# Recurrence of an RWKV layer: the solved blocks placed by ScalarE instead of GpSimd

### What does this kernel compute?

```python
# D_MODEL 1024, SEQ 512; RWKV_HEADS 16, RWKV_HEAD 64
def rwkv7_step(S, inp):
    r_t, dec_t, k_t, v_t, kk_t, a_t = inp
    sa = jnp.einsum('bhij,bhj->bhi', S, -kk_t)
    S = (S * dec_t[:, :, None, :]
         + sa[..., None] * (kk_t * a_t)[:, :, None, :]
         + v_t[..., None] * k_t[:, :, None, :])
    y = jnp.einsum('bhij,bhj->bhi', S, r_t)
    return S, y
...
    seq = (heads_t(r), heads_t(decay), heads_t(k), heads_t(v),
           kk.transpose(1, 0, 2, 3), heads_t(a))
    S0 = jnp.zeros((B, H, N, N), jnp.float32)
    _, y = lax.scan(rwkv7_step, S0, seq)
```

### What does the change do?

The helper `place` takes the copying function as an argument. Step 0's blocks are still placed by GpSimd. Those of the steps 1 to 7 are placed by ScalarE, in step `p - 1`, between its copies of `GX` and its copy of `Q`. GpSimd's loop keeps the addition alone, and its wait for the placed blocks is gone.

```diff
-    def place(self, g, p):
+    def place(self, g, copy, p):
...
         for b in range(4):
             s, o = slice(32 * b, 32 * b + 32), 32 * (b % 2)
-            done(g.tensor_copy(self.Tt[s, :, o:o + 32], turned[s, :, at].rearrange("p t u -> p u t")), "placed")
+            done(copy(self.Tt[s, :, o:o + 32], turned[s, :, at].rearrange("p t u -> p u t")), "placed")
         for b in (0, 2):
             s = slice(32 * b, 32 * b + 32)
-            done(g.tensor_copy(self.Ta[s, :, :], straight[s, :, at].rearrange("p t u -> p u t")), "placed")
+            done(copy(self.Ta[s, :, :], straight[s, :, at].rearrange("p t u -> p u t")), "placed")
...
         wait(g, "out_kept", p + 1)
-        wait(g, "placed", 6 * min(p + 2, KD))
         q = self.Q[:, :, :, :].rearrange("p i e t -> p (i e t)")
         done(g.tensor_tensor(q, q, self.RA[:, 0, p, :], ALU.add), "out_made")
...
                 self.solved_scalar(act, p)
+                if p + 1 < KD:
+                    self.place(act, lambda out, blocks: act.activation(out, blocks, ACT.Copy), p + 1)
                 self.output_scalar(act, p)
...
-        self.place(g, 0)
+        self.place(g, g.tensor_copy, 0)
...
         for p in range(KD):
-            if p + 1 < KD:
-                self.place(g, p + 1)
             self.output_pool(g, p)
```

### Where does the old version spend its time?

The page is one execution under the profiler, slowest core; times in us unless marked ns, Lnnn a source line. Parts: engine busy times, 40 slices in busy tenths (PEclk is TensorE's granted clock), DMA queues, the critical chain, the costliest instruction groups (busy, mean ns, idle before and its releaser), DMA issues.

```text
span 2394.6 us, 35553 instructions
## 1 busy us (share of the span) xinstructions
PE 2330.3 (97%) x13772; PEld 1878.6 (78%) x13772; DVE 1122.4 (47%) x1874; ACT 969.3 (40%) x1671; POOL 1089.4 (45%) x936
## 2 busy tenths in 40 slices
PE   7999999999999999989999999999999999999998
PEld 5777578888867778869878888888887778888887
DVE  5346544113134787553334551642697333651462
ACT  4565653222246573454333231235445533222222
POOL 4443464444532343337525554455345625455444
PEclk9999999999999999999999999999999999999999
DMA  3311012222421210024212232222223212223222
GB/s 132 108 62 60 19 45 97 97 97 97 154 71 44 71 62 20 4 86 144 89 53 88 97 106 97 88 97 80 71 80 115 93 49 88 88 93 117 78 99 71
DMA packets 58478, 197.81 MB, mean 83 GB/s; under 512 B 6752, under 2 KB 11616, under 8 KB 57824
## 3 DMA queue, kind: packets, MB, share of 16 engines
q1 hardware_dynamic: 53712, 188.83, 23.5%
q10 hardware_dynamic: 4624, 7.03, 0.9%
HBM read 193.74 MB, written 2.10 MB: 82 GB/s over the span
## 4 chain that ended last, share of the span: by engine, by line
PE 51%; DVE 4%; ACT 1%; POOL 0%; issue 0%; DVEq 0%; ACTq 0%
PE ps L373 12%; PE ps L375 12%; PE ps L374 12%; PE ps L461 3%; PE ps L460 3%; PE ps L459 3%; DVE ps L3360 3%; PE ps L3178 1%; PE ps L3201 1%; PE ps L3373 1%; PE ps L3375 1%; PE ps L3374 1%; PE ps L3188 0%; PE ps L3435 0%; ACT conv_y L3490 0%; ACT ys_hi L3492 0%
## 5 line engine op out<-in xcount | busy, mean ns | idle before, releaser
L483 POOL TENSOR_TENSOR w_lo<-raw,w_hi 128x512 fp32r<-128x512 f32 x342 | 447.5, 1309 | 890.3 <-ACT w_hi L475 890.3
L373 PE MATMUL ps<-ahead_hi,w_hi 128*128 128x512 f32 x1216 | 479.2, 394 | 1.9 <-issue 1.9
L375 PE MATMUL ps<-ahead_hi,w_lo 128*128 128x512 f32 x1216 | 473.9, 390 | 0.0
L374 PE MATMUL ps<-ahead_lo,w_hi 128*128 128x512 f32 x1216 | 473.7, 390 | 0.0
L484 POOL TENSOR_TENSOR w_lo<-raw,w_hi 128x512 fp32r<-128x512 f32 x342 | 451.6, 1320 | 0.0
L475 ACT ACTIVATE w_hi<-raw 128x1024 fp32r<-128x1024 f32 x342 | 352.9, 1049 | 168.9 <-PE ps L461 90.3
L761 DVE TENSOR_TENSOR x_stream<-x_stream,ps 128x512 f32<-128x512 f32 x79 | 54.4, 688 | 461.2 <-PE ps L375 274.9
L373 PEld LDWEIGHTS ps<-ahead_hi,w_hi 128*128 128x128 f32 x1216 | 228.6, 188 | 52.3 <-issue 4.9
L374 PEld LDWEIGHTS ps<-ahead_lo,w_hi 128*128 128x128 f32 x1216 | 228.8, 188 | 49.6 <-issue 2.4
L375 PEld LDWEIGHTS ps<-ahead_hi,w_lo 128*128 128x128 f32 x1216 | 228.7, 188 | 47.9
L3514 ACT ACTIVATE ffn_s<-ps 128x512 f32<-128x512 f32 x44 | 26.3, 598 | 321.9 <-DVE ps L3542 321.9
(11 more groups left out here) (481 smaller groups left out, 4569.2 us busy)
## 6 DMA issues: line engine op xcount, KB each, us to landing
raw<-in_wall SPq DMA_DIRECT2D x346, 512.0 KB, 3.2
x_stream<-in_x SPq DMA_DIRECT2D x8, 256.0 KB, 7.6
out_y<-x_stream SPq DMA_DIRECT2D x16, 128.0 KB, 1.9
lora_a<-in_lora_a ACTq DMA_DIRECT2D x1, 1280.0 KB, 10.4
dist<-in_consts SPq DMA_DIRECT2D x1, 1088.0 KB, 5.5
lora_b<-in_lora_b ACTq DMA_DIRECT2D x1, 1024.0 KB, 5.1
mem<-in_mem SPq DMA_DIRECT2D x1, 1024.0 KB, 4.8
gwb<-in_lora_b SPq DMA_DIRECT2D x1, 1024.0 KB, 7.3
```

Of the source, the lines that this page charges most:

```text
L373: pe.matmul(out, hi, src.hi[:, t, 0:width], start=first, stop=False)
L374: pe.matmul(out, hi, src.lo[:, t, 0:width], start=False, stop=False)
L375: return pe.matmul(out, lo, src.hi[:, t, 0:width], start=False, stop=last)
L483: e.tensor_tensor(self.w.lo[:, s, 0:512], self.raw[:, s, 0:512], as_float(self.w.hi[:, s, 0:512]), ALU.subtract)
```

### How fast was the old version?

| | |
|---|---|
| Time, median of 3 runs | 2397.19 us (2394.98 to 2397.54) |
| Profiled execution | 2396.34 us, span 2394.6 us |
| Mean granted TensorE clock | 0.991 |
| PE busy | 2330.3 us (97%) |
| DVE busy | 1122.4 us (47%) |
| ACT busy | 969.3 us (40%) |
| POOL busy | 1089.4 us (45%) |

### What happened to the run time?

Change in run time: +0.13%.

The kernel after takes 2399.55 us (median of 19 runs, 2398.03 to 2402.42) against 2396.33 us before (19 runs, 2393.93 to 2400.43): ratio 1.0013, interval 1.0007 to 1.0019. That is 3.2 us slower. The two sets of runs overlap, but the interval leaves out 1. The time lies inside the predicted range of 2394 to 2401; the forecast of "no change", by way of a sum of 0.0 us, was wrong.

A forecast was written before the change was run, and what follows sets the result against it. The prediction took TensorE, busy about 14.1 of every 15 us, to bound the recurrence. Nothing leaves or joins the path: seven times 0.0 us, sum 0, so no change at 2397 us, range 2394 to 2401.

The forecast's parts named there:

- The place: Recurrence, ScalarE between second copy into `GX` and copy into `Q`: six copies fit its 2.50 us idle, spare about 0.2 us.
- the price of the copies: ScalarE's placing copies in each of seven steps: 0.375 us each, starting 0.40 us apart, as its other 32x256 copies.
- The strongest case for slower: Strided copies on ScalarE take 0.6 us, `Q` starts 1.0 to 1.1 us later, seven steps lose 5 us: 2402 us; slower 8%.
- VectorE's times beside them look like those elsewhere: Recurrence, beside GpSimd's copies: answer to the strongest case for faster, that these slow other engines on the path; faster 4%.

### Why the prediction of no change was wrong

**The place was right.** The prediction put the six copies of 32x256 elements into ScalarE's idle time of 2.50 us between the second copy into `GX` and the copy into `Q`, and said that the path is touched once they outlast it by more than the slack. Both hold: with four of the six on ScalarE (2.66 us) the recurrence, from its first copy into `KT` to its last into `Q`, takes 123.16 us against 123.21 before. With all six it takes 126.92.

**The step that failed is the price of the copies.** It took 0.375 us each, 0.40 us apart, from ScalarE's copies of the same size, 2.4 us for six. Those read PSUM contiguously and write SBUF in short contiguous runs. The placing copies read every 32nd element of 4 bytes in SBUF: they take 0.65 us and start 0.68 us apart, 4.05 us for six. With contiguous sources and nothing else changed they take 0.41 us, and the kernel takes 2395.99 us, ratio 1.0002 (0.9993 to 1.0011). The size and the engine of a copy don't give its price alone; its stride counts too. Two rows of the kernel before had this price. GpSimd's own four placing copies took 2.70 us, 0.68 us apart, which makes 4.05 us for six and not the 3.8 that the prediction took off GpSimd. And there were ScalarE's gathering copies, of the same 32x256 shape but with a stride of 32 elements on the side that they write, in the listing of their line (duration ns min/median/max):

```profile
L2363 ACT ACTIVATE blocks<-ps x32: 604/644/665, 861.6 to 895.8; 32x256 f32<-32x256 f32 x32
```

The Trainium skill, "Advanced Engine Details and Errata", section "SBUF Cachelines", says that accesses within one 16-byte line run at full rate and that a new line for each access is penalised. By that rule a step of 128 bytes pays for every element; the traces agree, with 0.65 us against 0.41.

**The strongest case for slower had the first link, but not the rest.** It said: if the copies take 0.6 us, six take 3.6 us, `Q` starts 1.0 to 1.1 us late, and with 0.2 to 0.4 us of slack seven steps lose 5 us. The copies took 0.65 us each and 4.05 us for six, and `Q` starts 1.5 to 1.6 us after `W`. But TensorE waits at most 0.3 to 0.4 us for it: it has about 1.2 us in hand there (1.5 less 0.3, 1.6 less 0.4), not 0.2 to 0.4. With that slack, by an estimate, the 1.0 to 1.1 us of this case would have cost TensorE no wait for `Q` at all. Its 5 us come near the 3.7 us measured by luck, as the larger part of the loss comes another way.

**A second mechanism was not in the sum at all.** The prediction had GpSimd's addition start 0.6 us earlier, and found nothing in the way that GpSimd and VectorE overlap. As `Q` is late, the addition starts about 1.0 us later in the step. There VectorE's masks, which read PSUM, are in their second half or over, and the solver's products with both inputs in SBUF begin. In the three steps 0 to 2 such a product took 0.85, 1.39 and 1.34 us instead of 0.35, 0.41 and 0.31, 2.5 us more in sum, and each time it ended 0.2 to 0.3 us after the addition (1.28 us). With the addition cut to 8 of 512 columns, and ScalarE as late as before the cut, the products were short again, the recurrence lost 2.6 of its 3.7 extra us, and the whole kernel took 2396.93 us instead of 2399.55. The Trainium skill, "SBUF — State Buffer", section "Who interferes with whom", states that "a DVE instruction with two SBUF inputs contends with a GpSimd instruction that reads SBUF", and that the port pair which the two share is an exclusive lock, with the order of issue deciding who blocks. The trace agrees in the order, as all three products began after the addition: of its 1.28 us, the two that began 0.12 to 0.17 us into it lost 0.98 to 1.03 us, and the one that began 0.65 us into it lost 0.50.

The kernel before had signs of it. Beside GpSimd's copies a product of the solver twice took 0.75 and 0.77 us instead of 0.42 and 0.34, against the prediction's reading that VectorE's times beside them look like those elsewhere; moving the copies away from GpSimd takes these away, a small gain inside the loss. And ahead of the recurrence, beside GpSimd's subtractions with two inputs in SBUF, products of the same line took up to 1.41 us, as its listing (duration ns min/median/max) shows:

```profile
L2406 DVE TENSOR_TENSOR outer<-blocks,blocks x62: 191/364/1408, 879.8 to 971.5; 128x31 f32<-128x31 f32 x4, 128x60 f32<-128x60 f32 x4, 128x87 f32<-128x87 f32 x4, 128x112 f32<-128x112 f32 x4
```

The longest of them, 128x207 elements at 885.69, took 1.41 us beside a subtraction of 1.29 us that began at 885.58; in the recurrence, with GpSimd idle, the same size takes 0.37 us.

**Main cause.** Six strided copies, 4.05 us of ScalarE, outlast its 2.5 us of idle time and make the copy into `Q` 1.5 to 1.6 us late. Of the 3.7 us that this adds to the recurrence, 2.6 come from GpSimd's addition, which the late `Q` pushes onto VectorE's solver products, and 1.1 remain without it, with TensorE waiting for ScalarE itself (`Q` and the products by token). Both go when `Q` is back in time, by shorter copies (2395.99 us with contiguous sources) or by fewer of them (2396.64 us with two of the six back on GpSimd). The measured 3.2 us of the whole kernel fit the 3.7 us of the trace within the interval (1.7 to 4.6 us). That the time came out within 0.2% of the old one, as the prediction gave with 88%, is luck as far as its working goes: neither of the two effects was in its sum, and each is small beside 2396 us.

**What stays open.** The 1.1 us is net. With the small addition the first three steps (from the second copy into `GX` of one to that of the next) take 46.83 us against 47.03 before, and the last four 61.64 against 60.34: a loss of 1.3 us, and a gain of 0.2 that may come from GpSimd's copies being gone while the solver runs. No run took this gain apart. The effect of the hold-up on its own, with `Q` on time, wasn't tried.

### What carries over to other kernels?

Price a copy that changes engines from a row with the same stride on the same engine, not just the same shape: here the stride made 0.65 us out of 0.41. Six copies of 0.41 us end about with the idle time, and six of 0.65 us pass it by 1.5 us. Where the work put into a gap outlasts it, ask not only who waits for the next instruction of that engine, but what that instruction starts on a third engine, and beside what it will now run. Splitting the work so that this work ends about with the gap (four of the six copies) kept the time of before. Putting all six behind the copy into `Q` instead took 2422.58 us in one execution: `Q` was on time, but TensorE waited up to 3.3 us a step for a product by token, and its granted clock fell.

### What did the runs show of the hardware that was not expected?

A GpSimd addition of 128x512 with its inputs in SBUF stretched a VectorE product from 0.41 to 1.39 us and left masks of 0.68 us, with one input in PSUM, as they were. Where the product had begun first, it was GpSimd that got longer: in the kernel before, a product that began at 944.35 kept its 0.42 us, and the copy that began beside it at 944.41 took 0.85 us instead of 0.62. Strided copies of 32x256 cost nearly the same on the two engines: GpSimd 0.62 us (median), ScalarE 0.65, so that moving them between the two gained no time on the copy itself.
